# Expert weight slabs loaded by three, six, six and six for each turn of a ring of 21 places, in place of seven threes

**Trace summary.** How to read it: one execution, slowest core, us unless ns; L and a number is a source line. 1 busy time by engine, 2 the same in 40 slices (tenths; PEclk the granted TensorE clock), 3 DMA queues, 4 the chain that set the end, 5 groups by cost and what they waited for, 6 DMA issues and landing times.

```text
span 1529.6 us, 25846 instructions
## 1 busy us (share of the span) xinstructions
PE 1500.2 (98%) x11443; PEld 879.9 (58%) x11443; DVE 549.2 (36%) x675; ACT 431.8 (28%) x562; POOL 83.6 (5%) x126
## 2 busy tenths in 40 slices
PE   9999999999999999999999999999999999999878
PEld 7887888888888887887335333343333433433213
DVE  6655675655557664666301101001010110010101
ACT  7657653544445657453000000000000000000000
POOL 4211100200002110001000000000000000000000
PEclk9999999999999999999999999999999999999999
DMA  9655455665656554678999999999999999999996
GB/s 335 201 156 164 127 185 159 194 192 185 195 212 207 164 161 144 239 276 330 419 401 402 420 430 428 429 429 428 429 430 429 427 430 427 428 429 430 428 430 280
DMA packets 86415, 482.17 MB, mean 315 GB/s; under 512 B 11344, under 2 KB 13472, under 8 KB 64160
## 3 DMA queue, kind: packets, MB, share of 16 engines
q1 hardware_dynamic: 84784, 477.82, 80.3%
q0 software_dynamic: 1216, 2.17, 0.5%
q10 hardware_dynamic: 304, 0.53, 0.1%
HBM read 477.35 MB, written 3.15 MB: 314 GB/s over the span
## 4 chain that ended last, share of the span: by engine, by line
PE 89%; DMA 9%; DVE 1%; issue 0%; ACT 0%; DVEq 0%; SPq 0%; POOLq 0%
PE pa L2242 28%; PE ps L2242 19%; PE pa L2066 14%; PE pa L2068 13%; PE pa L2067 13%; DMA exp_raw<-in_moe_slabs 8%; PE ps L2236 0%; DMA w_raw<-in_w_mem_kv 0%; DMA gain<-in_mix_norm_g 0%; PE ps L1985 0%; PE ps L2415 0%; PE pa L2103 0%; PE ps L2392 0%; DVE r L1400 0%; PE ps L2025 0%
## 5 line engine op out<-in xcount | busy, mean ns | idle before, releaser
L2242 PE MATMUL pa<-exp_raw,xf 128*32 128x512 f32 (+1 forms) x5104 | 491.9, 542 | 16.6 <-DMA exp_raw<-in_moe_slabs 14.5
L2242 PEld LDWEIGHTS pa<-exp_raw,xf 128*32 128x32 f32 x5104 | 163.5, 110 | 326.1 <-issue 271.5
L1365 DVE TENSOR_TENSOR w_lo<-w_raw,w_hi 128x1024 fp32r<-128x1024 f32 x210 | 255.7, 1233 | 122.4 <-ACT w_hi L989 114.2
L989 ACT ACTIVATE w_hi<-w_raw 128x1024 fp32r<-128x1024 f32 (+1 forms) x212 | 220.1, 1053 | 130.1 <-PE pa L2068 117.6
L2242 PE MATMUL ps<-exp_raw,hf 128*32 128x256 f32 (+1 forms) x2032 | 246.7, 464 | 4.1 <-DMA exp_raw<-in_moe_slabs 4.0
L2066 PE MATMUL pa<-w_hi,r 128*128 128x512 f32 x600 | 239.7, 399 | 0.5 <-DVE r L1400 0.4
L1929 DVE TENSOR_TENSOR hs<-pa,hs 128x768 f32<-128x768 f32 (+3 forms) x32 | 23.7, 741 | 586.5 <-ACT hs L1318 586.5
L2067 PE MATMUL pa<-w_lo,r 128*128 128x512 f32 x600 | 234.0, 390 | 0.0
L2068 PE MATMUL pa<-w_hi,r 128*128 128x512 f32 x600 | 233.9, 390 | 0.0
L1318 ACT ACTIVATE hs<-pa 128x768 f32<-128x768 f32 (+3 forms) x32 | 20.4, 638 | 661.8 <-PE pa L2242 661.8
L2242 PEld LDWEIGHTS ps<-exp_raw,hf 128*32 128x32 f32 (+1 forms) x2032 | 91.6, 120 | 158.8 <-issue 128.3
(11 more groups left out here) (285 smaller groups left out, 856.4 us busy)
## 6 DMA issues: line engine op xcount, KB each, us to landing
exp_raw<-in_moe_slabs SPq DMA_DIRECT2D x82, 3072.0 KB, 31.0
exp_raw<-in_moe_slabs SPq DMA_DIRECT2D x86, 1024.0 KB, 8.6
w_raw<-in_w_in SPq DMA_DIRECT2D x104, 512.0 KB, 4.4
w_raw<-in_ff_w_gate_up SPq DMA_DIRECT2D x44, 512.0 KB, 4.5
w_raw<-in_ff_w_down SPq DMA_DIRECT2D x22, 512.0 KB, 4.1
w_raw<-in_w_out SPq DMA_DIRECT2D x16, 512.0 KB, 4.2
w_raw<-in_w_mem_kv SPq DMA_DIRECT2D x15, 512.0 KB, 4.6
w_raw<-in_w_br_sb SPq DMA_DIRECT2D x8, 512.0 KB, 3.3
```

The costliest lines, as they stand in the source:

```text
L989: act.activation(dst, raw, ACT.Copy).then_inc(hi_ready, 1)
L1365: dve.tensor_tensor(dst, raw, hi.bitcast(F32), ALU.subtract)\
L2242: return pe.matmul(dst, a, b, start=start, stop=stop, skip_group_check=True)
```

**Old kernel.**

| | us |
|---|---|
| median of the runs (lowest, highest) | 1531.35 (1530.23, 1532.05) |
| the profiled execution, its own time | 1531.39 |
| its span, first to last instruction | 1529.6 |
| PE busy in the span | 1500.2 (98%) |
| DMA queue 1 (weights), share of the 16 engines' time | 80.3% |
| mean granted clock of TensorE | 0.997 |

**Task.**

```python
logits = (t @ w_router).astype(jnp.float32)
top_val, top_idx = lax.top_k(logits, TOP_K)            # TOP_K = 2
top_w = jax.nn.softmax(top_val, axis=-1)
combine = jnp.sum(jax.nn.one_hot(top_idx, N_EXPERTS) * top_w[..., None], axis=1)
for e in range(N_EXPERTS):                             # N_EXPERTS = 8
    gt, up = jnp.split(t @ w_gate_up[e], 2, axis=-1)   # 1024 x 7168
    y = y + combine[:, e:e + 1] * ((jax.nn.silu(gt) * up) @ w_down[e])   # 3584 x 1024
```

**Patch.** From slot 2 on the loads of a turn are 3, 6, 6 and 6 slabs, at j = 0, 3, 9 and 15 of each 21 (`LOAD_OF`). SP waits until the last of a load's places is free, issues one DMA for the six slabs (two runs of 24 KB for each partition), and PE waits once for the six. Four of the seven semaphores stay in use. Slots 0 and 1 and the last six slabs of the loop are as before.

```diff
+LOAD_OF = {0: LOAD, 3: 2 * LOAD, 9: 2 * LOAD, 15: 2 * LOAD}
...
-            elif j % LOAD == 0:
+            elif j % EXP_RAW in LOAD_OF:
                 pe.wait_ge(more_ready[j % EXP_RAW // LOAD], load_ready(i, j))
...
                 for j in range(0, end, LOAD):
-                    sp.wait_ge(slab_used, i * EXP_SLABS + (PRE + j + LOAD - EXP_RAW))
-                    n, at = j % EXP_RAW, place(i, j)
-                    sp.dma_start(exp_raw[:, at:at + LOAD, :].rearrange("p a n -> p (a n)"),
-                                 moe_slabs[bass.ds(e, 1), j // LOAD]
-                                 .rearrange("e p a n -> (e p) (a n)"))\
-                        .then_inc(more_ready[n // LOAD], 16)
+                    if j % EXP_RAW not in LOAD_OF:
+                        continue
+                    n, at = LOAD_OF[j % EXP_RAW], place(i, j)
+                    sp.wait_ge(slab_used, i * EXP_SLABS + (PRE + j + n - EXP_RAW))
+                    sp.dma_start(exp_raw[:, at:at + n, :].rearrange("p (g a) n -> p g (a n)", a=LOAD),
+                                 moe_slabs[bass.ds(e, 1), j // LOAD:(j + n) // LOAD]
+                                 .rearrange("e g p a n -> p (e g) (a n)"))\
+                        .then_inc(more_ready[j % EXP_RAW // LOAD], 16)
```

**Predicted.** The prediction took the DMA transfers to bound the kernel's end, with PE close; rate 0, gap 3.7, tail 6.9 and clock 1.3 summed to 11.9 us on 1531.39, giving 1543.3 us, range 1537.0 to 1548.0.

**Outcome.** New time over old: 1.0083, so slower.

The changed kernel took 1543.44 us (median of four runs, 1542.23 to 1545.97), against 1531.24 us for the kernel before: a ratio of 1.0083, 95% interval [1.0071, 1.0096], 12.2 us more.

The account below looks back on a forecast made before the run.

Parts of the forecast that it names:

- The rate: Weight transfers in the full queue: 35 fewer loads change their speed by 0 us, with 2.5 us possible gain.
- The 0.07 us: Queue cost per load beside its bytes, at most 0.07 us, from landings of single slabs against loads of three.
- PE's lateness: Start of slot 4: PE idles 3.6 us before slab 3, then runs at the lower clock, and is 8.2 us late.
- The load that was to go out at 1336.3: Slot 6, slabs 9 to 14: issued 8.2 us after 1328.1, when nothing is queued any more.
- The gap: Slot 6: PE's lateness delays loads of six, the queue runs dry, and the transfers lose 3.7 us.
- one short dip near 1335 and none elsewhere: Sign in the changed kernel: DMA share stays at 1.00 except for one short dip near 1335 us.
- The restart: A load on an empty queue, in slot 6: 2.3 us more than its transfer, read from a load of one slab.
- Elsewhere the cover holds: Up to 1320 us, outside the gap: loads of three landed at least 19.9 us after issue, 5.3 over a six's 14.6.
- The tail: End of the last slot: slabs 30 to 32 wait for the last six, so PE's uncovered work ends 6.9 us later.
- The lower clock in the tail: Before the last load of six PE idles 2.6 us, so the lower clock follows and costs 1.3 us.

Follow-up runs that it names:

- 19 sixes: Changed kernel with threes for slabs 36 to 41 of slot 3, 3 to 8 of slot 4, 21 to 35 of slot 7, and all slots 5 and 6: 1531.30 us.
- 31 sixes: Changed kernel with threes for slabs 36 to 41 of slot 3, 3 to 8 of slot 4 and 21 to 35 of slot 7: 1533.78 us.
- the run with PE on time: Changed kernel with slabs 36 to 41 of slot 3 and 3 to 8 of slot 4 loaded as two threes each: 1538.56 us, ratio 1.0051.

**Why the prediction came out.**

- **The rate (0 us).** Right. With 19 sixes and cover the time is the kernel before's (0.9999). The 0.07 us hang on runs, not on loads: from landing to landing two threes and one six take the same 14.60 us with runs of 24 KB, and a six in runs of 48 KB takes 14.53. On the median 48 KB runs gained 2.0 us with 31 sixes and 1.0 with 19. The Trainium skill's fit of about 2.0 us for each DMA ("DMA: Bandwidth & Descriptors", the anatomy of one DMA) would have made 35 fewer loads worth 70 us; none of it is seen with a full queue.
- **PE's lateness.** Right in place and nearly in size. Idle time ahead of slab 3 of slot 4 was 4.30 us (forecast 3.6), then the lower clock. A window of the changed kernel just behind that idle time, and one behind the last large landing:

```profile
1127.10:1130.40 3.30, 2.71 (x16) 0.75 (x20) 0.00 (x0) 0.00 (x0) 0.00 (x0) 0.50 0.95 410
...
1510.50:1514.50 4.00, 4.00 (x24) 1.32 (x28) 0.00 (x0) 0.00 (x0) 0.00 (x0) 1.00 1.02 424
```

  The load that was to go out at 1336.3 went out at 1336.4. That lateness makes most of the gap is shown from both sides: taken away (1538.56), and lengthened by 7.7 us (7.6 us on the time). With PE on time up to 2.6 us of it were left.
- **The gap (3.7 us).** Measured 4.2 at the last large landing, but its course was not as told. I had one short dip near 1335 and none elsewhere; the DMA share is under 1.00 from 1250 to 1400 us. The restart was mis-sized: 3.6 us for a load of six at the changed kernel's best, where I took 2.3 from a load of one slab. Over all runs, loads of six that met less than 3.6 us of queue took 17.8 to 19.6 us, so 3.2 to 5.0 over the transfer of 14.6. The 0.6 us to the first byte of the Trainium skill ("DMA: Bandwidth & Descriptors", latency section) would have been further off. "Elsewhere the cover holds" failed with it: slabs 36 to 41 of slot 5 went out 2.5 us before the load ahead had landed, enough for a restart of 2.3, but they took 19.4 us and landed 1.5 us late. The slabs of the loads landed 2.6, 3.4 and 5.3 us late in slot 6, and about 1.1 us came back by the end.
- **The tail (6.9 us).** Measured 6.7: 22.9 us of work behind the landing in place of 16.2. A single six in the program gave it alone.
- **The lower clock in the tail (1.3 us).** Missed in the profiled execution. The idle time ahead of the last load was 2.38 us, and the granted clock behind it is 1.00 in the window above. After 2.02 us, before, it was 0.50. So idle time alone doesn't decide there; after 9.15 us, in the run with one six, the cost came.

That the forecast's 1543.3 lies 0.1 us from the median is luck. In the traced execution the change costs 10.8 us where I had 11.9: 1.3 us of clock that wasn't there and 0.2 too much of tail, against half a us of gap that I had too small. The other three runs of the changed kernel took 0.8 to 3.7 us more than the traced one, which lifts the median to the forecast; where they took it, no trace tells, and that stays open.

**What to carry to other kernels.**

In this kernel, whose ring is fed by a full queue, larger loads saved nothing measurable on the queue (0.9999 with 19 of them); they cost at both ends of a load, since the load is issued when its last place is free and used when its last byte is there. So look for the two places where the cover is thin: the last load, behind which work piles up that used to run under the transfers, and the stretch in which the engine is slower than the loads, where the queue gets shortest. Count both with the landing times of the old kernel: the tail is the work behind the last landing, and the gap is lateness plus restart minus what the queue still held.

**What had not been expected of the hardware.**

A load runs on 16 DMA engines, and they don't keep step. Between the first and the last of the 16 steps by which a load raises its semaphore (counted from the semaphore updates in the trace, at the landing times given):

| kernel | spread in us, at landing |
|---|---|
| before | 2.5 at 905, 5.6 at 1113, 8.7 at 1313, 10.2 at 1366, 11.7 at 1506 |
| changed | 3.2 at 905, 4.9 at 1113, 7.1 at 1269, 2.8 at 1283, 1.9 at 1371, 2.4 at 1510 |

In the kernel before the spread grows by about 1.4 us once in a slot, each time with one load that lands 8.7 us after the one ahead of it in place of 7.3. The trace shows what stands in the way there. In these loads the chain of packets that ends last can be followed back to a packet of 16 KB of queue 8, which carries instructions: in slot 4 it starts at 1147.97 and takes 1.10 us, and the weight packet behind it takes 1.38 us where others take 0.91, 1.57 us together. Such a packet comes every 14 us or so, and most don't show in a landing. No run took them away, so that they are the cause is read from the packets and not tried.

The last engine sets the landing. The Trainium skill ("DMA: Bandwidth & Descriptors", why a DMA increments its semaphore by 16) says the same: only the full 16 means that all data has landed. When the queue runs dry, the engines that are ahead stand still first, and the mean share falls before a landing is late. The load that lands at 1283.3 shows it: it went out at 1263.1, when the engine that was furthest ahead had been through for 1.6 us (1268.6 - 7.1 = 1261.5), and still it landed 14.7 us behind the load ahead, while the spread fell from 7.1 to 2.8 us. This fits the dip from 1250 us on, and the run with PE on time, which shows 403 GB/s and is 0.5 us late at the end. It also fits the us that came back behind the gap: in the changed kernel the engines were in step again at 1371, so the later hold-ups did not all fall on the last one, and the spread grew by 0.5 us from there on, in the kernel before by 1.5. So a dip of the mean DMA share is no measure of the time lost; the landings are.
